# Projection weights loaded and split as full slabs, and the second layer's first norm made piece by piece during the down product

### What is the reference?

```python
def decoder_layer(x, ...):
    x = x + 0.5 * swiglu(rmsnorm(x, g_ffn1), w1_ffn1, w3_ffn1, w2_ffn1)
    h = rmsnorm(x, g_mix)
    z = h @ w_in                                  # 1024 -> 5632
    qa, ka, va, qr, kr, vr, gr, gate_a, gate_r = jnp.split(z, ...)
    oa = attend(qa, ka, va)                       # 8 heads x 64
    o_r, s_new = retain(qr, kr, vr)               # 4 heads x 128
    o_r = head_groupnorm(o_r, gn_gain, gn_bias) * jax.nn.silu(gr)
    merged = jax.nn.sigmoid(gate_a) * (oa @ w_pa) + jax.nn.sigmoid(gate_r) * (o_r @ w_pr)   # 512 -> 1024 each
    x = x + merged @ w_o                          # 1024 -> 1024
    x = x + 0.5 * swiglu(rmsnorm(x, g_ffn2), w1_ffn2, w3_ffn2, w2_ffn2)
    return x, ka, va, s_new
```

### Which lines change?

The second half of a projection pair moves into the upper half of the first one's slab: four slabs of full size take the place of eight of half size. One slab is loaded by two transfers. The orders of the splits, of the merge pieces and of the sigmoids around them change with it. In layer 0, the second feed-forward's down product gets the norm pieces of layer 1's first norm between its slabs, and layer 1 no longer makes them at its start. A counter of VectorE's own links runs over both layers.

```diff
-WO = PROJ + 2 * DP
+WO = PROJ + DP
...
-    return v % 4, v // 4
+    pairs = [k * SLABS + PROJ + i for k in range(DEPTH) for i in range(DP)]
+    return v % 4, v // 4 + sum(p <= v and p % 4 == v % 4 for p in pairs)
...
-                def proj_slab(n):
-                    load(layer, 0, PROJ + n, (w_pr_v, w_pa_v)[n % 2], (0, 4), n // 2 * CW)
+                def proj_slab(i):
+                    sp.wait_ge(slab_used.sem, slab_used.after(layer, PROJ + i - 3))
+                    at = slot(layer, PROJ + i)[0]
+                    for half, src in enumerate((w_pr_v, w_pa_v)):
+                        dst = raw[:, at, half * 4 * CW:(half + 1) * 4 * CW].rearrange("p (k f) -> p k f", k=4)
+                        sp.dma_start(dst, src[ds(layer, 1), :, 0:4, ds(i * CW, CW)].rearrange("l p k f -> p (l k) f"))\
+                            .then_inc(raw_loaded[at].sem, 16)
...
                 # scalar engine
-                hi_slab(UP1)
-                act.wait_ge(gains_done.sem, 1)
-                for i in range(DP - 1):
-                    rms(0, i, G_FFN1)
-                    rms_square(0, i)
-                rms(0, DP - 1, G_FFN1)
-                hi_slab(UP1 + 1)
-                rms_square(0, DP - 1)
+                if layer == 0:
+                    hi_slab(UP1)
...
...
-                hi_slab(PROJ, 4)
-                hi_slab(PROJ + 1, 4)
+                hi_slab(PROJ)
                 act.wait_ge(z_done.sem, z_done.after(layer, evicted(Z_SLABS)))
                 act.activation(z[:, ZV:ZV + 4, :], z[:, ZV:ZV + 4, :], ACT.Sigmoid)
                 act.activation(z[:, ZVR:ZVR + 4, :], z[:, ZVR:ZVR + 4, :], ACT.Sigmoid).then_inc(gates_done.sem, 1)
...
                 for i in range(1, DP):
-                    hi_slab(PROJ + 2 * i, 4)
-                    hi_slab(PROJ + 2 * i + 1, 4)
+                    hi_slab(PROJ + i)
                     if i > 1:
                         merge_hi(i - 2)
                 hi_slab(WO)
                 merge_hi(DP - 2)
+                hi_slab(WO + 1)
                 merge_hi(DP - 1)
-                hi_slab(WO + 1)
                 hi_slab(WO + 2)
...
-                ffn(1, 2, UP2, DOWN2, None)
+                ffn(1, 2, UP2, DOWN2, (lambda i: rms(3, i, G_FFN1, layer + 1)) if layer + 1 < DEPTH else None)
...
                 # tensor engine
+                def proj_half(i, part, bank, hi, lo):
+                    for t in range(2):
+                        for k in range(4):
+                            col = (4 * part + k) * CW + t * P
+                            last = triple(ps[:, bank + t, 0:T], w_hi[:, (PROJ + i) % 2, col:col + P], w_lo[:, slot(layer, PROJ + i)[0], col:col + P],
+                                          hi[:, k, :], lo[:, k, :], k == 0, k == 3)
+                    if part:
+                        last.then_inc(slab_used.sem, 1)
...
+                    pe.wait_ge(split_done.sem, split_done.after(layer, PROJ + i + 1))
                     pe.wait_ge(or_lo_done.sem, or_lo_done.after(layer, 1))
-                    slab(0, PROJ + 2 * i, bank, or_hi, or_lo, 0, 4)
+                    proj_half(i, 0, bank, or_hi, or_lo)
                     pe.wait_ge(oa_lo_done.sem, oa_lo_done.after(layer, 1))
-                    slab(0, PROJ + 2 * i + 1, bank + 2, oa_hi, oa_lo, 0, 4)
+                    proj_half(i, 1, bank + 2, oa_hi, oa_lo)
...
                 # vector engine: the layer's first norm as on the scalar engine, and
-                if layer:
-                    x_add(DP - 1, 0, 6, 0.5, layer)
...
-                lo_slab(PROJ, 4)
+                lo_slab(PROJ)
                 z_half(21, 0)
                 z_half(21, 1)
-                lo_slab(PROJ + 1, 4)
...
                 for i in range(1, DP):
-                    lo_slab(PROJ + 2 * i, 4)
-                    merge(i - 1)
-                    lo_slab(PROJ + 2 * i + 1, 4)
-                    merge_sum(i - 1)
+                    lo_slab(PROJ + i)
                     if i > 1:
                         merge_lo(i - 2)
+                    merge(i - 1)
+                    merge_sum(i - 1)
                 lo_slab(WO)
                 merge_lo(DP - 2)
                 merge(DP - 1)
```

More of the change, by code:

```diff
@@ L308, in trunk @@
         mg_done = signal("mg_done", DP)
-        LINKS = 32
-        dve_link = signal("dve_link", LINKS)
+        dve_link = signal("dve_link")
         pool_passed = signal("pool_passed")
@@ L400, in _ @@
                 z_slab(21)
-                for n in range(2 * DP):
-                    proj_slab(n)
+                for i in range(DP):
+                    proj_slab(i)
                 for i in range(DP):
@@ L491, in hi_slab, with rms @@
                     hi(0, n, chunks)
-                def rms(r, i, g0):
+                def rms(r, i, g0, of=layer):
                     act.wait_ge(x_done.sem, x_done.after(layer, DP * r - DP + i + 1))
                     for c in (2 * i, 2 * i + 1):
-                        last = act.activation(h_hi[:, c, :], xT[:, c, :], ACT.Copy, scale=gain(layer, g0 + c))
+                        last = act.activation(h_hi[:, c, :], xT[:, c, :], ACT.Copy, scale=gain(of, g0 + c))
                     last.then_inc(h_hi_done.sem, 1)
@@ L548, in _ @@
                 eps_col = EPS
-                hi_slab(UP1)
-                act.wait_ge(gains_done.sem, 1)
-                for i in range(DP - 1):
-                    rms(0, i, G_FFN1)
-                    rms_square(0, i)
-                rms(0, DP - 1, G_FFN1)
-                hi_slab(UP1 + 1)
-                rms_square(0, DP - 1)
+                if layer == 0:
+                    hi_slab(UP1)
+                    act.wait_ge(gains_done.sem, 1)
+                    for i in range(DP - 1):
+                        rms(0, i, G_FFN1)
+                        rms_square(0, i)
+                    rms(0, DP - 1, G_FFN1)
+                    hi_slab(UP1 + 1)
+                    rms_square(0, DP - 1)
                 ffn(0, 0, UP1, DOWN1, lambda i: rms(1, i, G_MIX))
@@ L1229, in rows_out @@
                 dve.tensor_copy(y_rows[0:TS, 2, i * CW:(i + 1) * CW], ps[0:TS, 2 * (i % 2) + 1, 0:CW]).then_inc(y_dve.sem, 1)
+            links = [0]
             for layer in range(DEPTH):
-                links = [0]
                 def link(ins):
@@ L1237, in link @@
                     ins.then_inc(dve_link.sem, 1)
-                    dve.wait_ge(dve_link.sem, dve_link.after(layer, links[0]))
+                    dve.wait_ge(dve_link.sem, links[0])
                 def lo(q, k, chunks=KC):
@@ L1254, in x_add, with rms @@
                                              xT[:, 2 * i:2 * i + 2, :], ALU.mult, ALU.add).then_inc(x_done.sem, 1)
-                def rms(r, i, g0):
+                def rms(r, i, g0, of=layer):
                     dve.wait_ge(h_hi_done.sem, h_hi_done.after(layer, 4 * r + i + 1))
                     for c in (2 * i, 2 * i + 1):
-                        last = dve.scalar_tensor_tensor(h_lo[:, c, :], xT[:, c, :], gain(layer, g0 + c),
+                        last = dve.scalar_tensor_tensor(h_lo[:, c, :], xT[:, c, :], gain(of, g0 + c),
                                                         h_hi[:, c, :].bitcast(F32), ALU.mult, ALU.subtract)
@@ L1328, in ffn @@
                         rms_add(r + 1, DP - 1)
[L1330 to L1333, removed]
-                if layer:
-                    x_add(DP - 1, 0, 6, 0.5, layer)
-                rms(0, DP - 1, G_FFN1)
-                lo_slab(UP1 + 1)
-                rms_add(0, DP - 1)
+                if layer == 0:
+                    lo_slab(UP1)
+                    for i in range(DP - 1):
+                        rms(0, i, G_FFN1)
+                        rms_add(0, i)
+                    rms(0, DP - 1, G_FFN1)
+                    lo_slab(UP1 + 1)
+                    rms_add(0, DP - 1)
                 ffn(0, 0, UP1, DOWN1, lambda i: rms(1, i, G_MIX))
@@ L1602, in _ @@
                 attn_lo()
-                lo_slab(PROJ, 4)
+                lo_slab(PROJ)
                 z_half(21, 0)
                 z_half(21, 1)
-                lo_slab(PROJ + 1, 4)
                 def merge(i):
                     bank = 4 * (1 - i % 2)
-                    dve.wait_ge(slab_used.sem, slab_used.after(layer, PROJ + 2 * i + 2))
+                    dve.wait_ge(slab_used.sem, slab_used.after(layer, PROJ + i + 1))
                     dve.wait_ge(gates_done.sem, gates_done.after(layer, 2))
@@ L1660, in _ @@
                 rms_add(2, 3)
-                ffn(1, 2, UP2, DOWN2, None)
-                assert links[0] == LINKS, links
+                ffn(1, 2, UP2, DOWN2, (lambda i: rms(3, i, G_FFN1, layer + 1)) if layer + 1 < DEPTH else None)
             dve.wait_ge(slab_used.sem, slab_used.after(DEPTH, 0))
```

### What did one profiled run look like?

The page is one execution under the profiler, slowest core; times in us unless marked ns, Lnnn a source line. Parts: engine busy times, 40 slices in busy tenths (PEclk is TensorE's granted clock), DMA queues, the critical chain, the costliest instruction groups (busy, mean ns, idle before and its releaser), DMA issues.

```text
span 1539.3 us, 28725 instructions
## 1 busy us (share of the span) xinstructions
PE 1515.3 (98%) x11881; PEld 1431.3 (93%) x11881; DVE 839.6 (55%) x944; ACT 660.6 (43%) x687; POOL 144.0 (9%) x269
## 2 busy tenths in 40 slices
PE   9999999999999999999999999999999999999998
PEld 7999999998777999999999999999987689999998
DVE  4655545456337665554465554554663466655543
ACT  5444346434216454443264444453341354544432
POOL 1000000233322000000000000013332210000000
PEclk9999999999989999999999999999999899999999
DMA  7555454686966545554555544548878636555452
GB/s 265 165 164 166 159 170 149 219 278 220 292 205 221 185 144 164 163 163 158 171 160 164 165 159 153 183 151 245 267 247 272 201 109 192 165 163 163 157 164 94
DMA packets 240913, 284.67 MB, mean 185 GB/s; under 512 B 8080, under 2 KB 223440, under 8 KB 240816
## 3 DMA queue, kind: packets, MB, share of 16 engines
q1 hardware_dynamic: 219120, 212.48, 43.5%
q0 software_dynamic: 21216, 69.49, 13.8%
q10 hardware_dynamic: 480, 1.33, 0.2%
HBM read 275.01 MB, written 8.26 MB: 184 GB/s over the span
## 4 chain that ended last, share of the span: by engine, by line
PE 89%; ACT 4%; DVE 3%; DMA 2%; issue 1%; ACTq 0%; POOLq 0%; POOL 0%; DVEq 0%
PE ps L743 25%; PE ps L745 24%; PE ps L744 24%; PE ps L899 4%; PE ps L909 2%; PE ps L982 2%; ACT w_hi L488 1%; PE ps L1036 1%; DVE w_lo L1244 1%; PE ps L1020 1%; DMA attn_s<-in_state_ret 1%; PE ps L889 1%; DMA kv<-in_cache_v 1%; ACT prob_p L643 0%; DMA kv<-in_cache_k 0%
## 5 line engine op out<-in xcount | busy, mean ns | idle before, releaser
L743 PE MATMUL ps<-h_hi,w_hi 128*128 128x288 f32 x2112 | 639.8, 303 | 2.9 <-DVE w_lo L1244 2.0
L744 PE MATMUL ps<-h_hi,w_lo 128*128 128x288 f32 x2112 | 625.6, 296 | 0.0
L745 PE MATMUL ps<-h_lo,w_hi 128*128 128x288 f32 x2112 | 623.9, 295 | 0.0
L1244 DVE TENSOR_TENSOR w_lo<-raw,w_hi 128x2048 fp32r<-128x2048 f32 (+2 forms) x204 | 441.8, 2166 | 278.8 <-ACT w_hi L488 278.7
L488 ACT ACTIVATE w_hi<-raw 128x2048 fp32r<-128x2048 f32 (+2 forms) x204 | 370.0, 1814 | 384.0 <-PE ps L745 381.6
L743 PEld LDWEIGHTS ps<-h_hi,w_hi 128*128 128x128 f32 x2112 | 398.5, 189 | 26.9 <-issue 19.2
L744 PEld LDWEIGHTS ps<-h_hi,w_lo 128*128 128x128 f32 x2112 | 399.6, 189 | 0.7
L745 PEld LDWEIGHTS ps<-h_lo,w_hi 128*128 128x128 f32 x2112 | 400.2, 189 | 0.0
L745 PE MATMUL ps<-arena,w_hi 128*128 128x288 f32 x704 | 208.6, 296 | 0.0
L743 PE MATMUL ps<-arena,w_hi 128*128 128x288 f32 x704 | 208.3, 296 | 0.0
L744 PE MATMUL ps<-arena,w_lo 128*128 128x288 f32 x704 | 205.5, 292 | 0.0
(11 more groups left out here) (200 smaller groups left out, 1400.7 us busy)
## 6 DMA issues: line engine op xcount, KB each, us to landing
raw<-in_w_ffn SPq DMA_DIRECT2D x104, 1024.0 KB, 5.3
raw<-in_w_in SPq DMA_DIRECT2D x44, 1024.0 KB, 6.6
kv<-in_cache_k POOLq DMA_DIRECT2D x128, 256.0 KB, 3.9
kv<-in_cache_v POOLq DMA_DIRECT2D x128, 256.0 KB, 4.3
raw<-in_w_ffn SPq DMA_DIRECT2D x32, 896.0 KB, 4.8
raw<-in_w_o SPq DMA_DIRECT2D x8, 1024.0 KB, 5.7
attn_s<-in_state_ret SPq DMA_DIRECT2D x8, 512.0 KB, 9.9
out<-attn_s SPq DMA_DIRECT2D x8, 512.0 KB, 3.5
```

Of the source, the lines that this page charges most:

```text
L743: pe.matmul(out, w, x, start=start, stop=False)
L744: pe.matmul(out, wl, x, start=False, stop=False)
L745: return pe.matmul(out, w, xl, start=False, stop=stop)
L1244: dve.tensor_tensor(w_lo[:, at, 0:n], raw[:, at, 0:n], w_hi[:, k % 2, 0:n].bitcast(F32), ALU.subtract)\
```

### What were the times without the change?

| what | value |
|---|---|
| median of three runs | 1542.71 us |
| profiled execution, its own time | 1541.01 us |
| its span | 1539.3 us |
| mean granted TensorE clock | 0.988 |
| PE (TensorE) busy | 1515.3 us, 98% |
| DVE (VectorE) busy | 839.6 us, 55% |
| ACT (ScalarE) busy | 660.6 us, 43% |
| L1244 w_lo, mean of all sizes | 2166 ns |
| w_lo of a full slab (128x2048), VectorE's timeline | 2.29 us; the second output slab's from 541.57 to 543.86 |
| L488 w_hi, mean of all sizes | 1814 ns |
| PE's wait for w_lo, whole span | 5.6 us in 7 waits, longest 1.3 |
| of it in layer 0's projections, 504 to 550 us | 1.8 us in 2 waits, and 1.3 us under "issue" |

### Faster or slower?

The kernel now needs 0.68% less time.

The changed kernel takes 1530.63 us (median of 16 runs, 1516.52 to 1542.71); in the same comparison the kernel before takes 1539.63 us (16 runs, 1528.38 to 1551.51). The two medians are 9.0 us apart. The ratio, which leaves out the few slow runs, is 0.9932, with a 95% interval of 0.9908 to 0.9957: faster by 0.7%, or about 10 us, with anything from 7 to 14 us inside the interval. The profiled execution took 1530.79 us, with a span of 1529.0 us at a mean granted clock of 0.991.

What follows compares the result with a forecast made beforehand. TensorE, busy 98% of the span, sets the end. Projections gain 3.4 - 1.9 = 1.5 us per layer, 3.0 in all, plus 2.1 at the boundary: 5.1 off 1542.7, so 1537.5 us, 8 times in 10 between 1530 and 1543.5.

Steps and rivals of the forecast that it cites:

- Full slabs take away the stalls between half and full slabs: Projections: full slabs split in 4.2 us, inside the 6.34 us a slab is used, so stalls at the size change go.
- 3.4 us per layer was lost before: Projections before the change: 2.5 us lost up to the w_hi at 543.02, about 0.9 more for the next slab's w_lo.
- The sigmoids ahead of the second pair's w_hi cost 1.9 us per layer: Projections: a new wait of 1.9 us, with the second pair's w_hi behind sigmoids that hold ScalarE for 3.42 us.
- Both waits at the boundary go, 2.1 us: Layer boundary: TensorE's waits of 0.8 us for the last h_lo and 1.3 us for the second up slab's w_lo go.
- The merges behind full-size splits may make the output slabs wait, 3 us more per layer: Projections, strongest way to the other side: second pair delayed more, merges queue, output slabs wait again; about 1544 us.
- 0.3% is as much as the runs differ among themselves: Whole kernel: the summed gain, 5.1 us of 1542.7 or 0.3%, equals the differences among the runs of before.

### Why was the prediction right or wrong?

The prediction was 1537.5 us, 5.1 us less than before, and "within 1%". The direction and the places were right, and 0.7% is within 1%; but the measured gain, 9 to 10 us, was about twice the forecast, and the steps that failed are sizes in its sum. The forecast started from 1542.71 us, the median of three runs; over 16 runs the kernel before takes 1539.63, so 3.1 of the 6.9 us between 1537.5 and 1530.63 are the start's.

**The main cause of the gain is that two of TensorE's three stops for weight splits in each layer's projections, and both of its stops at the layer boundary, are gone: 2.75 us in each layer's projections and 2.70 at the boundary, 8.2 us, read from TensorE's start times in the traces.** In the projections the two that went are 1.44 us at the step from half to full slabs and 1.24 at the second output slab; the third, at the second pair behind the sigmoids, stayed (0.86 before, 0.96 after). With full projection slabs and their order alone, without the norm part, the two projection stretches shortened as in the whole change (to 39.24 and 39.24 us) and the boundary not at all; with the norm part alone the boundary shortened by the same 2.7 us and the projections hardly (41.93 and 42.21 before, 41.95 and 41.93). The granted clock is 1.00 in these stretches in every kernel. The median of 16 runs against 16 fell by 9.0 us, and the ratio's interval of 7 to 14 us holds 8.2. What goes beyond it isn't shown to be the change's: the stretches that nobody edited scatter by more.

Point by point:

- *Full slabs take away the stalls between half and full slabs, because the split of 4.2 us fits inside the 6.34 us of a slab.* Right. After the change four slabs in a row end 6.34 to 6.35 us apart. But "full slabs" is only part of it: in the old kernel, exchanging two lines of ScalarE so that the second output slab's w_hi is no longer behind the last merged piece gave 1.15 us per layer of the 2.75. The prediction had this wait in its sum (about 0.9), as a thing the larger slabs bring, and did not name the exchange.
- *3.4 us per layer was lost before.* Too small. TensorE's starts give 3.8 us in each layer, 2.75 that the change won and 1.05 that it left. The prediction took the second output slab at 0.9 from the w_hi that starts at 543.02 to the w_lo that ends at 543.86; but by its pace TensorE should have gone on at 542.76, and it did at 544.00.
- *The sigmoids ahead of the second pair's w_hi cost 1.9 us per layer.* **This is the term that failed most.** The wait is there, and moving that w_hi ahead of the sigmoids removed it, but it costs 1.05 us. The prediction also calls it new ("A new one comes"), but the same wait stood in the kernel before, with 0.86 us lost, because the second pair's w_hi was behind the sigmoids there too. By its own figures the sum is 516.9 - 515.15 = 1.75 and not 1.9; that is the small part of the error. The prediction took the 3.42 us from the start of the table load to the w_hi behind the sigmoids as one block that begins when the last input slab has been copied. In the trace after, the load of 1.28 us runs at 506.75, right behind the first pair's w_hi, while ScalarE waits for that copy anyway; only the two sigmoids are left behind it, and the second pair's w_hi starts 2.6 us after the last input slab ends, not 3.9. In the kernel before, the load came after the second half slab's w_hi, at 509.90, and so in the way: the same instruction is hidden or not by what stands ahead of it. The Trainium skill, page "ScalarE: Activation LUTs", section "What ACT_TABLE_LOAD costs", gives about 1283 ns for the load and another 1380 ns of drain. The trace agrees with the first, 1.28 us; it doesn't show the second: with the w_hi moved, the load follows 0.02 us after it and the sigmoid 0.01 us after the load.
- *Both waits at the boundary go, 2.1 us.* They went, but were worth 2.70. I added up listed waits. The wait list counts from the end of the last matmul under way, while TensorE has stopped starting new ones earlier: in the remaining wait of the kernel after, 0.79 us is listed and 0.96 is missing between the starts. The boundary had two such waits, and listed 2.1 for 2.7 lost; each projection stretch had three, listed 3.1 for 3.8 lost.
- *The merges behind full-size splits may make the output slabs wait, 3 us more per layer.* Not so: after the change the output slabs show no wait.

The sum mended: 1.7 us from the smaller sigmoid cost, 0.8 from the larger loss before, 0.6 at the boundary, on top of 5.1, is 8.2.

- *0.3% is as much as the runs differ among themselves.* They differ by more: 0.7% between the three runs it had, 1.5% between 16. The reason lies elsewhere in the kernel. In the stages that multiply cached values and carry the state, the granted clock falls to 0.50 at times (matmuls of 288 columns then start every 0.24 us instead of 0.13), and two executions of the same code there took 115.6 and 126.6 us. The Trainium skill, page "TensorE: Matmul & The Clock Gate", section "HAM oscillation — how this bites in real kernels", describes matmul groups that wait for a transfer and start again at the low clock. At the fall looked at here the trace doesn't show that: no wait of TensorE is listed from 1184 to 1215 us in the kernel before, and it counts as busy in all of it. The transfers are dense just before the fall (DMA share 1.01 and 1.05) and the matmuls come in groups of changing shapes; what causes the fall was not tested and stays open.

### What carries over to other kernels?

When one engine is 98% busy, price a change by the start-to-start gaps of its instructions, not by the wait list, which leaves out part of each stop. A chain that prepares the next operand has to fit inside the time of the present one: smaller pieces shorten both, but fixed work and foreign work in the same queue (a merge, a sigmoid, a norm) don't shrink with them, so their place in the queue counts as much as the size of the pieces. And when single executions scatter by more than the gain, cut the spans at common events: stretches with the same code repeated within 0.3 us here where the whole kernel moved by over 10. Check the mark at the end as well: one set on the engine that prepares operands was 0.3 us off the time of the engine that sets the end.

### What did the runs show of the hardware?

- A table load on ScalarE is not tied to the wait of the function that needs it: it ran 4.9 us before the sigmoid did (506.75 against 511.64), in time that was idle.
- Right after a stop TensorE needs 0.21 us to its second start where the pace is 0.13 (518.25 to 518.46).
- In the same kernel a matmul of 288 columns starts every 0.13 us at a granted clock of 1.00 and every 0.24 us at 0.50.
- The start has two lengths, 34.2 to 34.4 us and 36.3 to 36.4 us, with a mean granted clock over the first 40 us of 1.00 in the short ones and 0.91 in the long ones. Both occur with the old and the new code, so it is 2 us that no edit here decides.
